# Head norms from two banks instead of three, a value bias added on VectorE, and key halves exchanged by ScalarE copies

### What is the reference?

```python
# first stack, each layer
u = h @ w_in[l] + b_in[l]
q_lat, kv_lat, k_rope, q_sb, k_sb, v_sb, gate_mla, gate_sb = jnp.split(u, IN_SPLIT_POINTS, axis=-1)
...
k = jnp.concatenate([k_nope, k_rope_h], axis=-1)     # 4 heads of 128 + 64
q = rms_norm(q, g_q_head[l])                         # mean over the 192 of a head
k = rms_norm(k, g_k_head[l])
q = jnp.concatenate([q[..., :QK_NOPE_DIM], rope(q[..., QK_NOPE_DIM:], positions)], axis=-1)
k = jnp.concatenate([k[..., :QK_NOPE_DIM], rope(k[..., QK_NOPE_DIM:], positions)], axis=-1)
y_mla = causal_softmax_attention(q, k, v_mla)
y_sb = stick_breaking_attention(q_sb, k_sb, v_sb)    # v_sb holds its part of b_in
...
# second stack, each layer: 8 query heads and 2 key heads of 64, twice (a and b)
ka = rmsnorm(ka.reshape(B, n, N_KV_A, HEAD_DIM), kg_a)
kb = rmsnorm(kb.reshape(B, n, N_KV_B, HEAD_DIM), kg_b)
ka = apply_rope(ka, *rope)
kb = apply_rope(kb, *rope)
```

### Which lines change?

It does three things. The third bank of each head-norm job held the sums of tiles 4 and 5; now there are two banks, the root is formed for four tiles, and the halves of tiles 4 and 5 are scaled each with the root of its own head, in eight scalings instead of six. The bias of the stick-breaking values was a product of one row of ones and the bias row in the same bank; now the bias lies on all partitions, loaded after the first four projection tiles, and VectorE adds it as it reads the bank. The exchanged key halves were a product and a copy out of its bank; now ScalarE copies each half from one half of the partitions to the other, behind the roots of the first two query tiles. The columns of constants that only the removed products used are gone, and banks later in a plan move up.

```diff
-    out += [ ("qa", 0), ("swap", 1), ("khalf", 0),
-           ("ss", 2), ("qa", 1), ("khalf", 1), ("ss", 3), ("swap", 2), ("qa", 2), ("swap", 3), ("ss", 4)]
+    out += [ ("qa", 0), ("swap", 1),
+           ("ss", 2), ("qa", 1), ("ss", 3), ("swap", 2), ("qa", 2), ("swap", 3), ("ss", 4)]
...
-        out += each("q", 6) + each("k", 4) + each("vmla", 2) + each("ssq", 3) + each("ssk", 3) + each("vsb", 2)
+        out += each("q", 6) + each("k", 4) + each("vmla", 2) + each("ssq", 2) + each("ssk", 2) + each("vsb", 2)
...
-    put("ident", np.concatenate([row == col, row == col[:, :64]], 1))
+    put("ident", row == col)
...
-    put("colhalf", (np.arange(192)[None, :] // 64 != 1) * np.ones((P, 1)))
...
-        vrow = room[0:1, 512:1536].rearrange("p (a b) -> p a b", a=2)
+        vrow = room[:, 512:1536].rearrange("p (a b) -> p a b", a=2)
...
 # GpSimd's queue
-            pool.dma_start(vrow[:, :, :], par1[0:1, :, N1:N1 + 512]).then_inc(par_in, 16)
             pool.dma_start(posi[:, :], positions.partition_broadcast(P)).then_inc(pos_in, 16)
             R.phase("b0")
             pool.wait_ge(*R.evac("lat", 3))
             pool.dma_start(pars2[:, :, :], par2).then_inc(second_in, 16)
+            pool.dma_start(vrow[:, :, :], par1[:, :, N1:N1 + 512]).then_inc(bias_in, 16)
...
 # TensorE, first stack
-                    bank = R.bank(job, 2)
-                    product(job, 2, [(bank[:, m * T:(m + 1) * T], [(colhalf[0], sq[:, s0 + 2 * m]),
-                                                                   (colhalf[1], sq[:, s0 + 2 * m + 1]),
-                                                                   (block64, sq[:, rope[m]])]) for m in range(2)])
...
-                    terms.append((ones[0:1, :], vrow[:, L, :]))
                     product("vsb", i, [(R.bank("vsb", i)[:, :], terms)])
...
 # TensorE, second stack
-                    elif job == "khalf":
-                        pe.wait_ge(*k_ready.take())
-                        product("khalf", i, [(R.bank("khalf", i)[:, :], [(swap64, kf2[:, i])])])
...
-                        if i == 0 and b == "a":
-                            pe.wait_ge(*R.evac("khalf", 1))
+                        if i == 0:
+                            pe.wait_ge(*k_moved.take())
...
 # ScalarE, first stack
                 for job in ("ssq", "ssk"):
-                    act.wait_ge(*R.evac(job, 2))
-                    root(ms[:, :, :], rs[:, :, :], sq[:, 0:6])
+                    act.wait_ge(*R.evac(job, 1))
+                    root(ms[:, 0:4], rs[:, 0:4], sq[:, 0:4])
...
 # ScalarE, second stack, behind the root of a query tile
-                    elif job == "khalf":
-                        act.wait_ge(*R.full("khalf", i))
-                        A(kg2[:, i], R.bank("khalf", i)[:, :], ACT.Copy).then_inc(*R.freed("khalf", i))
+                        if i in (2, 3):
+                            act.wait_ge(*k_ready.take())
+                            A(kg2[0:64, i - 2], kf2[64:128, i - 2], ACT.Copy)
+                            A(kg2[64:128, i - 2], kf2[0:64, i - 2], ACT.Copy).then_inc(*k_moved.inc())
...
 # VectorE, first stack
-                    for m in range(3):
+                    for m in range(2):
                         dve.wait_ge(*R.full(job, m))
                         mean(ms[:, 2 * m:2 * m + 2], R.bank(job, m)[:, :].rearrange("p (a b) -> p a b", a=2), 192, job)\
                             .then_inc(*R.freed(job, m))
-                    dve.wait_ge(*R.evac(job, 2))
-                    newton(ms[:, :, :], rs[:, :, :], sq[:, 0:6])
-                    for j in range(6):
-                        src = krw if job == "ssk" and j >= 4 else f[:, j]
-                        ins = STT(f[:, j], src, q1(L, g, j // 4), rs[:, j], ALU.mult, ALU.mult)
+                    dve.wait_ge(*R.evac(job, 1))
+                    newton(ms[:, 0:4], rs[:, 0:4], sq[:, 0:4])
+                    for j in range(4):
+                        side = slice(64 * (j % 2), 64 * (j % 2) + 64)
+                        turned = krw if job == "ssk" else f[:, 4 + j // 2]
+                        STT(f[:, j], f[:, j], q1(L, g), rs[:, j], ALU.mult, ALU.mult)
+                        ins = STT(f[side, 4 + j // 2], turned[side], q1(L, g, 1)[side], rs[side, j], ALU.mult, ALU.mult)
                     ins.then_inc(*ready.inc())
+                if L == 0:
+                    dve.wait_ge(bias_in, 16)
                 for i in range(2):
                     dve.wait_ge(*R.full("vsb", i))
-                    nc.vector.tensor_copy(X[:, 2 * i:2 * i + 2, T:2 * T], R.bank("vsb", i)[:, :].rearrange("p (a b) -> p a b", a=2))\
-                        .then_inc(*R.freed("vsb", i))
+                    TT(X[:, 2 * i:2 * i + 2, T:2 * T], R.bank("vsb", i)[:, :].rearrange("p (a b) -> p a b", a=2),
+                       vrow[:, L].rearrange("p (a b) -> p a b", a=2), ALU.add).then_inc(*R.freed("vsb", i))
```

More of the change, by code:

```diff
@@ L295 @@
 NC_FIRST = CONST["window"][0]
-NC_BOTH = CONST["colhalf"][0]
+NC_BOTH = CONST["rowhalf"][0]
 NC_SECOND = NC_BOTH + NC_COLS - NC_FIRST
@@ L450, in const_of @@
             return cst[:, at + j * w:at + (j + 1) * w]
-        ident, ones, block64 = const_of("ident", 0, P), const_of("ones"), const_of("block64")
-        swap32, swap64, tri = const_of("swap32"), const_of("ident")[:, 64:192], const_of("tri")
-        colhalf = [const_of("colhalf")[:, 64 * j:64 * j + P] for j in range(2)]
+        ident, ones, block64 = const_of("ident"), const_of("ones"), const_of("block64")
+        swap32, tri = const_of("swap32"), const_of("tri")
         def share_of(layer):
@@ L573, in blocks_of @@
             return out
-        names = ("matrix_ready", "shift_ready", "picks_ready", "one_ready", "angles_done", "logits_copied", "sq_ready", "tile_squared", "sum_ready", "next_sum", "norm_log", "root_ready", "h_scaled", "h_ready", "act_step", "dve_step", "log_ready",
+        names = ("matrix_ready", "shift_ready", "picks_ready", "one_ready", "angles_done", "logits_copied", "sq_ready", "tile_squared", "sum_ready", "next_sum", "norm_log", "root_ready", "h_scaled", "h_ready", "act_step", "dve_step", "log_ready", "k_moved",
                  "softplus_ready", "lat_ready", "q_scaled", "k_scaled", "sb_ready", "q_ready", "k_ready", "top_ready",
@@ L579, in two_stacks @@
                  "parts_ready", "values_ready", "first_gate")
-        (matrix_ready, shift_ready, picks_ready, one_ready, angles_done, logits_copied, sq_ready, tile_squared, sum_ready, next_sum, norm_log, root_ready, h_scaled, h_ready, act_step, dve_step, log_ready, softplus_ready,
+        (matrix_ready, shift_ready, picks_ready, one_ready, angles_done, logits_copied, sq_ready, tile_squared, sum_ready, next_sum, norm_log, root_ready, h_scaled, h_ready, act_step, dve_step, log_ready, k_moved, softplus_ready,
          lat_ready, q_scaled, k_scaled, sb_ready, q_ready, k_ready, top_ready, probs_ready, probs_normed,
@@ L586, in two_stacks @@
         front_in = [ctx.enter_context(nc.semaphore(f"front{n}_in")) for n in range(4)]
+        bias_in = ctx.enter_context(nc.semaphore("bias_in"))
         tables_in = ctx.enter_context(nc.semaphore("tables_in"))
         held_in = [ctx.enter_context(nc.semaphore(f"held{n}_in")) for n in range(len(HELD_ALL))]
-        vrow = room[0:1, 512:1536].rearrange("p (a b) -> p a b", a=2)
+        vrow = room[:, 512:1536].rearrange("p (a b) -> p a b", a=2)
         posi = area(1280, T).bitcast(I32)
@@ L1475, in _ @@
                 A(csig[:, j], R.bank("row", j)[:, :], ACT.Sigmoid).then_inc(*c_ready.inc())
-            act.wait_ge(par_in, 32)
+            act.wait_ge(par_in, 16)
             act.wait_ge(const_in, 16)
@@ L1981, in _ @@
             chunk_sums(2)
-            dve.wait_ge(par_in, 32)
+            dve.wait_ge(par_in, 16)
             dve.wait_ge(x_in, 16)
```

### What does the profiler show before the change?

How to read it: one execution, slowest core, us unless ns; L and a number is a source line. 1 busy time by engine, 2 the same in 40 slices (tenths; PEclk the granted TensorE clock), 3 DMA queues, 4 the chain that set the end, 5 groups by cost and what they waited for, 6 DMA issues and landing times.

```text
span 2851.7 us, 31288 instructions
## 1 busy us (share of the span) xinstructions
PE 2533.3 (89%) x12852; PEld 1635.2 (57%) x12852; DVE 970.6 (34%) x2096; ACT 551.3 (19%) x1234; POOL 13.5 (0%) x27
## 2 busy tenths in 40 slices
PE   7899999899999999999999997988799997656565
PEld 5678888768888754444444442432377885323232
DVE  6622550641474244444652220220245433101010
ACT  2411210330211155320001011111344001100000
POOL 0000000000000000000000000000000000000000
PEclk9999999999999999999999999999999998878788
DMA  9614654631755410123325899999812549999998
GB/s 395 259 60 177 236 205 185 236 142 60 292 232 207 148 60 30 56 92 157 139 117 231 349 428 427 428 427 428 344 60 89 217 170 418 427 428 427 427 427 347
DMA packets 53431, 711.72 MB, mean 250 GB/s; under 512 B 5807, under 2 KB 7871, under 8 KB 10161
## 3 DMA queue, kind: packets, MB, share of 16 engines
q1 hardware_dynamic: 50482, 695.13, 59.4%
q0 software_dynamic: 2816, 14.66, 1.3%
HBM read 708.72 MB, written 1.05 MB: 249 GB/s over the span
## 4 chain that ended last, share of the span: by engine, by line
PE 69%; DMA 24%; DVE 3%; ACT 3%; issue 1%; SPq 0%; POOL 0%; DVEq 0%; ACTq 0%
PE bank L673 68%; DMA ring<-weights 21%; DMA h<-held 2%; PE bank L672 1%; DVE ring L1517 1%; DMA X<-x_cols 1%; ACT work L1387 0%; ACT work L1395 0%; DVE work L1542 0%; DVE work L1543 0%; ACT work L1453 0%; DVE X L1570 0%; DVE small L1769 0%; ACT work L1363 0%; ACT work L1243 0%
## 5 line engine op out<-in xcount | busy, mean ns | idle before, releaser
L673 PE MATMUL bank<-h,ring 128*128 128x256 f32 (+1 forms) x3840 | 1026.1, 427 | 32.4 <-ACT h L1250 24.8
L673 PEld LDWEIGHTS bank<-h,ring 128*128 128x128 f32 x3840 | 736.6, 193 | 308.3 <-issue 215.3
L673 PE MATMUL bank<-ring,work 128*32 128x256 f32 (+1 forms) x4448 | 569.5, 513 | 204.3 <-DMA ring<-weights 201.6
L673 PEld LDWEIGHTS bank<-ring,work 128*32 128x32 f32 (+1 forms) x4448 | 213.8, 132 | 536.7 <-issue 308.7
L673 PE MATMUL bank<-work,ring 128*128 128x256 f32 (+1 forms) x1728 | 455.3, 420 | 2.7 <-ACT work L1318 1.3
L673 PEld LDWEIGHTS bank<-work,ring 128*128 128x128 f32 x1728 | 327.7, 190 | 113.9 <-issue 77.7
L673 PE MATMUL bank<-work 128*128 128x128 f32 (+4 forms) x1256 | 221.6, 397 | 33.0 <-ACT work L1387 10.3
L1517 DVE SCALAR_TENSOR_TENSOR ring<-ring,crow 128x1024 f32<-128x1024 f32 x192 | 229.3, 1221 | 29.1 <-DMA ring<-weights 28.6
L1949 DVE TENSOR_TENSOR work<-bank,work 128x512 f32<-128x512 f32 (+1 forms) x32 | 17.9, 558 | 610.6 <-ACT work L1443 610.6
L673 PEld LDWEIGHTS bank<-work 128*128 128x128 f32 (+3 forms) x1256 | 146.1, 184 | 97.2 <-issue 41.8
L1570 DVE SCALAR_TENSOR_TENSOR X<-bank,mod,X 128x256 f32<-128x256 f32 x152 | 67.8, 481 | 225.3 <-PE bank L673 224.5
(11 more groups left out here) (188 smaller groups left out, 1331.5 us busy)
## 6 DMA issues: line engine op xcount, KB each, us to landing
ring<-weights SPq DMA_DIRECT2D x326, 2048.0 KB, 19.8
ring<-weights SPq DMA_DIRECT2D x8, 1024.0 KB, 12.7
h<-held POOLq DMA_DIRECT2D x2, 2048.0 KB, 32.3
cst<-held POOLq DMA_DIRECT2D x2, 768.0 KB, 25.6
work<-held POOLq DMA_DIRECT2D x2, 768.0 KB, 31.2
X<-x_cols SPq DMA_DIRECT2D x1, 1024.0 KB, 16.5
X<-x_cols POOLq DMA_DIRECT2D x1, 1024.0 KB, 17.8
crow<-held POOLq DMA_DIRECT2D x2, 512.0 KB, 22.8
```

Of the source, the lines that this page charges most:

```text
L673: nc.tensor.matmul(o, l, r, start=start, stop=stop)
```

### What were the times without the change?

| what | value |
|---|---|
| three runs, median | 2849.1 us |
| the profiled execution, its own time | 2853.47 us |
| its span in the profile | 2851.7 us |
| TensorE busy (PE) | 2533.3 us, 89% |
| VectorE busy (DVE) | 970.6 us, 34% |
| ScalarE busy (ACT) | 551.3 us, 19% |
| chain that ended last | PE 69%, DMA 24%, DVE 3%, ACT 3% |

### What did the forecast say?

In the first stack VectorE's chain to the first attention scores was taken as the bound, giving 13.0 us for two layers; 13.0 + 0.5 (key halves) - 0.9 (bias load) = 12.6 us, so 2836.5 us, range 2831 to 2843.

### Did it help?

Run time stayed within half a per cent, down by 0.18%.

The changed kernel takes 2844.38 us (median of 20 runs, 2841.57 to 2847.66) against 2848.65 us (20 runs, 2844.01 to 2851.59). The ratio is 0.9982 with a 95% interval of 0.9976 to 0.9988: 5.1 us faster, between 3.4 and 6.8 us. The forecast was a gain of 12.6 us.

The account below looks back on a forecast made before the run.

Parts of the forecast that it names:

- That VectorE's chain decides when the scores begin: First stack, both layers: VectorE's chain stays later than TensorE, so its 6.5 us saving counts, not TensorE's 7.5 us.
- The size of the chain's saving, 6.5 us per layer: VectorE, first stack: 2.6 us earlier start, 5.0 us narrower roots and steps, 0.6 us mean step, less 1.7 us added work.
- That TensorE's removed bias work is merely worthless, the later of two finishes counting: First stack: two bias products of 1.12 us per layer leave TensorE, but only the shorter of the two engines' savings counts.
- The bias load, 1.2 us less 0.3 us: First layer's weight wait: reading 0.5 MB of bias loses 1.2 us at 427 GB/s; smaller constants return 0.3 us.
- The key halves, 0.5 us for both layers: Second stack: removed key-exchange products mostly filled TensorE's wait for ScalarE's squares; 0.5 us gained, ScalarE's four copies fit its gaps.
- That a gain travels to the end: Later transfer-bound stages: weight loads wait for released slots, so the gain passes through; otherwise bandwidth sets the stream, giving 2850 us.

### Why was the prediction wrong: the direction and the chain held, the price of idle time did not?

The forecast was 2836.5 us, 12.6 us below before; measured were 2844.38 us, 5.1 us faster by the ratio. **The main cause of the outcome: the shorter norm chain gives 10.8 us when it is changed alone, and the bias part (the addition on VectorE in place of TensorE's bias products, with its load of 0.5 MB) takes about half of it back.** It took away products that had cost nothing, because TensorE waits for VectorE there, and in the first layer TensorE's longer waits were followed by passes at half clock. With products that add zero put back in their place, the kernel is 9.4 us faster than before instead of 5.1 us, and with the bias load moved to a quiet moment 12.5 us instead of 6.6 us. More work for TensorE made the kernel faster: the gain of the added products is 4.3 us in one pair, whose 95% intervals overlap a little, and 5.9 us in the other, where every run with them is faster than every run without.

**That VectorE's chain decides when the scores begin.** Right. TensorE lost 7.5 us of products per layer, the scores came 5.5 us earlier after the first norm product in the second layer (31.9 instead of 37.4 us), and TensorE's waits ahead of them grew from 1.06 to 0.92 + 2.07 us. With the bias products kept the same stretch of the first layer takes 32.05 us, without them 32.10 us.

**The size of the chain's saving, 6.5 us per layer.** Somewhat too high. The two correcting steps fell from 1.76 to 1.23 us each and the wait for ScalarE from 4.65 to 3.37 us, close to the terms. The four half-width scalings per job cost more than the sum allowed: eight scalings run from 580.74 to 584.29 us, 3.55 us, where six took 2.46 us. That is 1.1 us more per job instead of 0.8; the rest are tenths in the waits. Two layers give 11 instead of 13 us. The norms alone measured 10.8 us (7.1 to 14.8), but that so close an agreement comes from the chain alone is luck: in the traces the norms alone also run the first scores of both layers at full clock, 3.2 us less in each layer than in the profiled execution before.

**That TensorE's removed bias work is merely worthless, the later of two finishes counting.** This is the step that failed. It set the price of a longer wait at nothing. The products added back in the same place won 4.3 us with the early bias load and 5.9 us with the late one, and the traces show where. In the first layer of the whole change the two groups from the first scores on took 14.34 us at a granted clock of 0.76, and the branch products after them 8.67 us; with the products that add zero they took 11.16 us at 1.00 and 6.98 us, 4.9 us less. In the pair with the bias load moved, it is 15.93 against 11.16 us, 4.8 us less. The kernel before had lost these 3.2 us at the scores too (14.34 us at 0.76, behind a wait of 1.05 us), and the norms alone had won them: the bias part gave that back. The times show that the products are worth 4 to 6 us; that the difference lies in passes at half clock is what one trace of each kernel shows, and when a wait lets the clock fall is not shown. In the second layer the whole change waits 0.92 and 2.07 us as in the first, and the groups behind run at full clock, 11.16 us.

The Trainium skill, in "TensorE: Matmul & The Clock Gate", section "What's actually happening", says that the slow clock is the default and that activity releases it. The traces agree as far as this: four passes of 256 columns and four of 512 took 2.9 us from start to start behind a 1.35 us wait, the 512 ones 1.98 us of it, and 5.3 us behind a 3.63 us wait, the 512 ones 3.62 us. Its section "HAM oscillation — how this bites in real kernels" describes waits for transfers that bring the slow clock back before each group of products; here that wait of 3.63 us was for ScalarE, and the 2.07 us ahead of the scores were for VectorE.

**The bias load, 1.2 us less 0.3 us.** The mechanism was right; the size may be low. In the three kernels with the early load TensorE's group behind the scaled latents starts at 83.6 to 84.3 us, in the five others at 82.2 to 82.9 us. In the whole change TensorE waits 3.68 instead of 1.30 us ahead of it, and it then takes 5.49 instead of 2.88 us, but the next wait shrinks from 4.67 to 1.71 us, so that only 1.1 us of lateness go on from there. Moving the load behind the key tiles won 1.5 us in the changed kernel and 3.1 us in the one with products that add zero, both within the intervals.

**The key halves, 0.5 us for both layers.** As good as right: the copies alone left the time where it was (0.9999, 0.999 to 1.0008). TensorE waits 1.18 us for ScalarE's squares where it waited 0.32 us behind the removed product.

**That a gain travels to the end.** Right from the second layer on. In the profiled executions the changed kernel is 1.8 us ahead at the first scores of the first layer (138.84 against 140.66 us), and level with the kernel before at the norm products of the second (570.50 against 570.43 us): the branch products in between took 8.67 instead of 6.98 us. Then it is 8.55 us ahead at the branch products of the second layer (632.29 against 640.84 us), 8.53 us ahead at the first scores of the second stack (1029.43 against 1037.96 us), and 9.2 us at the end, through all the transfer-bound passes. Of the 8.55 us, 5.5 are the chain; 3.2 are the scores, which ran at 0.76 in the profiled execution before, itself 4.8 us above the median of its kernel.

**What stays open.** The bias alone costs 8.5 us, while it costs 5.7 us on top of the norms (the difference of 10.8 and 5.1); the intervals of these figures overlap. In its trace all of the loss stands ahead of the second layer's norm products, where it is 8.14 us behind: 2.76 us at the first layer's norm products, 0.37 us in the chain to the scores, 1.55 us in the two groups from the scores on, 1.67 us in the branch products, and 1.79 us in later passes in which both kernels run the same program. And the half clock is not the same in every execution: the kernel before has it behind the first scores of the second layer (5.37 + 9.26 us), and the kernel with the copies alone, the same code there, has not (4.22 + 7.17 us). Likewise 2.8 us between the whole change and the same kernel with the added products stand ahead of those products, where both run the same program. One trace of each kernel can't say how often such stretches come. The price of the removed products rests on the medians; the traces show only where it can lie.

### What carries over to other kernels?

Where TensorE waits for another engine's chain, first ask what its products there cost, and take them away only if the chain gets shorter with them: here 2.2 us per layer of such products were free, and removing them lost 4 to 6 us. Price a longer wait by the granted clock of the stretch behind it, read from the windows around the wait and in more than one trace, and try cheap filler before giving up on a change that shortens a chain. Test the parts of a bundled change singly: one part gained 10.8 us, one lost 8.5 us, one did nothing, and the sum looked like a small success.

### What did the runs show of the hardware that was not expected?

- Scalings of 64 partitions by 256 columns are no cheaper than those of 128: 0.47 to 0.48 us for both, and eight in a row that alternate between the two shapes take 0.44 us each (3.55 us in all), where six full ones take 0.41 us each.
- ScalarE's copy of 64 partitions by 512 columns from one half of the partitions to the other took 628 ns within its work memory, against 598 ns for the copy of 128 by 512 out of a bank: two copies for one bank read, 1.26 us against 0.60 us, hidden in ScalarE's idle time.
- The same two groups of passes took 11.16 us at a granted clock of 1.00 and 14.34 to 15.93 us at 0.76 to 0.68. Waits of 0.9 and 2.1 us within 8 us stood ahead of them in both layers of the whole change, and only the first layer lost the clock; the kernel before lost it in both behind a single wait of 1.05 us.
- A product of one row of ones by 512 columns took 1.05 us from start to start for its two passes (589.48 to 590.53 us before), more than the 0.88 us of a full one (7.03 us for 16 passes): few rows saved nothing on TensorE here.
